# A two-layer hybrid transformer block on 8 cores: modulation in bf16, steps placed anew, and squares added in pairs on GpSimd

## The chip, the cores and the metric

The kernel runs on all 8 NeuronCores of one Trainium2 chip. Each core runs the same program on its own 4 of the 32 samples; there is no exchange between cores. The time is that of the slowest core, in microseconds of device time. Engines are named as the profile names them: PE is TensorE (PEld its weight loads), DVE is VectorE, ACT is ScalarE, POOL is GpSimd, SP is SyncE, which here only issues DMAs.

## What is computed

Two layers over latent tokens (2048 per sample, width 1024) and a context prefix (256 per sample). Cut to what matters:

```python
for l in range(2):
    m = silu(c) @ w_mod[l] + b_mod[l]        # (B, 6*1024): shift, scale, gate, twice; c_ctx gives those of the context
    h = rms_norm(x, norm1_g[l]) * (1 + sc1) + sh1
    q, k, v, cu, pu = split(h @ w_in[l])
    attn = window_attention(rope(q), rope(k), v, k_ctx, v_ctx, sink[l])   # keys within +-128, all context keys
    mix = concat([attn, conv_module(cu), pool_mixer(pu)])
    x = x + g1 * (mix @ w_out[l])
    h2 = rms_norm(x, norm2_g[l]) * (1 + sc2) + sh2
    g, u = split(h2 @ w_ffn_in[l])
    x = x + g2 * ((silu(g) * u) @ w_ffn_out[l])
    # the context prefix goes through the same, but in the last layer only its keys and values are made
return rms_norm(x, final_g)
```

`rms_norm(x) = x / sqrt(mean(x*x) + eps) * g`. All inputs and the output are fp32.

## The kernel before

**Tiles and steps.** Tokens lie along the free axis, 512 to a tile, and the 1024 channels are 8 chunks of 128 partitions. A core has 34 tiles: 18 in layer 0 (the first two are context) and 16 in layer 1. Four tiles are in work at once. In step `s`, tile `f = s` goes through the feed-forward part, `a = s + 1` through attention, convolution, pooling and the output projection, `p = s + 2` through the input projection, and `n = s + 3` through its first norm.

**The order.** `slot_steps(s)` writes one step as 60 places `h[0]` to `h[59]`, each a list of small items, such as `("FU", f, ch, part)`, 8 matmuls of the up projection. `STEPS` is all of them in a row, and every engine walks the same list in order and does what of each item is its own. Where an item stands in the list is thus its place in the queue of every engine. The feed-forward matmuls stand first in each place: `FU` (22 chunks, 2 halves) in places 0 to 43, `FD`, the down projection (8 outputs, 2 halves of 11 matmuls), in 44 to 59. Everything else is dealt out between them.

**Items that the change touches.** `M` is a piece of the modulation (256 columns of `w_mod`, 16 matmuls with 5 right-hand columns); the first 20 pieces of layer 0 take fp32 weights straight from six staging buffers `stg`. `cw` casts a weight piece from the same buffers. `H`, `K`, `V`, `U`, `Q` are the input projection. `S`, `PV`, `nm`, `tr` are scores, values, normalising and transposing of one query block; POOL masks the scores of the outermost keys. `T` and `Y` are the window sums of pooling (POOL, DVE), `C` the convolution on PE, fed by the DMA `hs`; `LN`, `LR`, `LE`, `L3`, `L4` its LayerNorm; `W` is the output projection, 8 outputs; `fa` the final scaling, `so` the store, `xn` and `xw` the loads of activations.

**The norms.** Each of the kinds N1 (before the input projection), N2 (before the feed-forward), FN (final) and KN (context keys of layer 1) has four `sq` items. ACT squares two chunks into a bf16 buffer, and the `st` item of PE adds both chunks over the partitions with a matrix of ones, two matmuls of 512 columns (line 679). After the fourth, ACT takes Ln (`rs`) and Exp (`re`), and `ap` applies norm and modulation on DVE and ACT.

**Waits.** An engine's counter is raised after an item, and whoever needs the item waits for the count. `FD`'s first outputs wait until both readers of their PSUM bank are done, through `dv_t["FU"]`, although the tile of the first half is last read by the operation that raises `dv_g`.

Of the kernel before, what the change touches and what calls it, by code (L numbers as in the profile page):

```python
# [12 lines left out]
S = 2048  # L13
# [176 lines left out]
def slot_steps(s):  # L190
    h = [[] for _ in range(60)]
    f, a, p, n = s, s + 1, s + 2, s + 3
    if s == -3:
        h[40] += [("xn", 0), ("s0",)] + [("M", 0, m) for m in range(8)]
        h[59] += [("cw", 0), ("cw", 1), ("cw", 2)]
    if s == -2:
        h[0] += [("H", 0, 0, 1), ("H", 0, 0, 0), ("cw", 3)]
        h[1] += [("K", 0), ("V", 0), ("cw", 4)]
        h[2] += [("H", 0, 1, 1), ("H", 0, 1, 0), ("cw", 5)]
        h[3] += [("cs",)]  # L200
    if s == -1:
# [65 lines left out]
    if 0 <= n < NTILE:  # L267
        n0 = 49 if s in LATE else 35
# [119 lines left out]
STG = [x for x in STEPS if x[0] == "cw" or (x[0] == "M" and x[1] == 0 and x[2] < 20)]  # L388
# [42 lines left out]
def mm_count(x):  # L431
    return {"M": 16, "st": 2, "H": 8, "K": 8, "KK": 8, "V": 32, "KW": 32, "U": 8, "Q": 8, "S": 2, "PV": 8, "tr": 4, "C": 32, "LN": 4,
# [17 lines left out]
def build_program():  # L450
# [63 lines left out]
    nv = [sb("nv%d" % i, [128, TT], F32) for i in range(2)]  # L514
    t1 = sb("t1", [128, 2, TT], F32)
# [28 lines left out]
    with contextlib.ExitStack() as st:  # L544
# [7 lines left out]
        po_mask, po_T, po_halo, po_self = (sem(n) for n in ("po_mask", "po_T", "po_halo", "po_self"))  # L552
# [12 lines left out]
        dv_cw, dv_cf, ac_cf = sem("dv_cw"), sem("dv_cf"), sem("ac_cf")  # L565
# [57 lines left out]
        def _(e):  # L623
# [29 lines left out]
            for x in STEPS:  # L653
                t = x[0]
                if t == "M":
                    l, p = x[1], x[2]
                    if x in STG_N:
                        w, cT = stg[STG_N[x] % 6], cTs
                        e.wait_ge(dm_stg[STG_N[x] % 6], 16 * (STG_N[x] // 6 + 1))
                        e.wait_ge(ac_const, 1)  # L660
# [821 lines left out]
```

## Time and profile before

| what | value |
|---|---|
| median of 4 runs | 6963.92 us (6593.13 to 7188.25) |
| the profiled execution | 6581.63 us, span 6580.0 us |
| spans of the cores | 6533.8 to 6580.0 us |
| granted clock of TensorE, mean of a core | 0.967 to 0.974 |
| PE busy | 6159.2 us (94%) |
| DVE busy | 2962.9 us (45%) |
| ACT busy | 2530.3 us (38%) |
| POOL busy | 558.1 us (8%) |
| DMA | 1162.01 MB, mean 177 GB/s |

"Busy" counts the time in which an engine works on at least one instruction. Matmuls overlap: one of 512 columns is shown at about 380 ns, while the next starts 216 ns after it. A busy PE is therefore not a PE at its limit, and the distance between the starts tells its pace. "Granted clock" is the share of full speed that the throttle left. The first tile's feed-forward begins at 333 us; the head before it computes the modulation of layer 0 and fills the pipeline.

### The profile page before, as it was taken

Reading aid. Unit: us, or ns where it says so; the run is one execution under the profiler, and the core shown is the slowest. Engines: PE = TensorE matmul, PEld = TensorE weight load, DVE = VectorE, ACT = ScalarE, POOL = GpSimd, SP = SyncE. Lnnn points to the kernel's source line nnn. Section 1 sums busy time; section 2 is a strip of 40 time slices with the busy share of each in tenths; the row PEclk is TensorE's granted clock in tenths of the full one; section 3 lists DMA queues with packets and bytes.
Section 4 is the critical chain, followed back from the end, with each engine's and each line's share of the span. In section 5 each row is a group of like instructions: output and inputs, shape, how many; then the busy total and the mean of one; then the engine's idle time right before and its main releaser. Section 6 shows DMA issues by size and latency. Waiting matters only on the chain.

```text
span 6580.0 us, 109733 instructions; the slowest of 8 cores (6533.8 to 6580.0 us)
## 1 busy us (share of the span) xinstructions
PE 6159.2 (94%) x35388; PEld 2812.7 (43%) x35388; DVE 2962.9 (45%) x4544; ACT 2530.3 (38%) x3313; POOL 558.1 (8%) x659
## 2 busy tenths in 40 slices
PE   6769999999999999999999999999999999999998
PEld 4524444444444444444444444444444444444443
DVE  2244444444444444444444445444445444444543
ACT  2233333433344333344443443344334334443332
POOL 0000110011101100000000110000100000001100
PEclk9679999999999999999999999999999999999999
DMA  7498666666666566645544555444455554454444
GB/s 221 138 248 230 182 183 195 192 177 191 190 197 196 186 194 194 194 159 178 171 163 168 178 172 172 156 155 164 157 167 170 176 170 140 167 163 159 158 148 145
DMA packets 256511, 1162.01 MB, mean 177 GB/s; under 512 B 34672, under 2 KB 87152, under 8 KB 175344
## 3 DMA queue, kind: packets, MB, share of 16 engines
q1 hardware_dynamic: 249024, 1111.88, 51.8%
q0 software_dynamic: 6960, 43.13, 4.6%
q8 instruction: 328, 5.37, 0.3%
q14 instruction: 199, 1.63, 0.1%
HBM read 1052.92 MB, written 117.96 MB: 178 GB/s over the span
## 4 chain that ended last, share of the span: by engine, by line
PE 79%; DVE 5%; issue 5%; DMA 4%; ACT 4%; SPq 1%; POOL 1%; DVEq 0%; ACTq 0%; POOLq 0%
PE fb L650 32%; PE fb L826 17%; PE sp L650 9%; PE sp L803 7%; PE sp L730 3%; PE sp L755 3%; DMA sring<-wb 3%; PE sp L679 2%; PE fb L669 2%; PE sp L778 2%; ACT sq L857 1%; DVE nv L1057 1%; SPq L1419 1%; DVE xw L1065 1%; DVE cva L1153 1%
## 5 line engine op out<-in xcount | busy, mean ns | idle before, releaser
L650 PE MATMUL fb<-xmF,fring 128*128 128x512 bf16 x11968 | 2807.5, 380 | 23.2 <-ACT fring L965 12.7
L650 PEld LDWEIGHTS fb<-xmF,fring 128*128 128x128 bf16 x11968 | 1108.4, 98 | 1328.6 <-issue 145.9
L826 PE MATMUL fb<-actb,fring 128*128 128x512 bf16 x5984 | 1371.7, 387 | 93.8 <-DVE actb L1206 92.0
L826 PEld LDWEIGHTS fb<-actb,fring 128*128 128x128 bf16 x5984 | 590.9, 99 | 838.5 <-issue 178.4
L934 ACT ACTIVATE PT<-sp 128x1024 bf16<-128x1024 f32 x640 | 655.8, 1025 | 549.0 <-PE sp L730 543.8
L972 ACT ACTIVATE fs<-fb 128x512 f32<-128x512 f32 x748 | 445.9, 596 | 1052.2 <-PE fb L650 1048.0
L1203 DVE SCALAR_TENSOR_TENSOR fs<-fs,fb 128x512 f32<-128x512 f32 x748 | 512.1, 685 | 721.5 <-ACT fs L972 719.5
L650 PE MATMUL sp<-xmP,sring 128*128 128x512 bf16 x3008 | 712.5, 391 | 52.7 <-DMA sring<-wb 38.6
L1206 DVE TENSOR_TENSOR actb<-fb,fs 128x512 bf16<-128x512 f32 x748 | 517.5, 692 | 420.2 <-PE fb L650 392.0
L857 ACT ACTIVATE sq<-xw 128x1024 bf16<-128x1024 f32 x200 | 209.2, 1053 | 965.8 <-DVE xw L1196 922.4
L1214 DVE SCALAR_TENSOR_TENSOR xw<-fb,modT,xw 128x512 f32<-128x512 f32 x272 | 204.2, 751 | 632.4 <-PE fb L826 632.4
L650 PEld LDWEIGHTS sp<-xmP,sring 128*128 128x128 bf16 x3008 | 301.0, 100 | 436.1 <-issue 107.2
L1196 DVE SCALAR_TENSOR_TENSOR xw<-sp,modT,xw 128x512 f32<-128x512 f32 x272 | 204.2, 751 | 500.5 <-PE sp L803 498.6
L1263 POOL TENSOR_SCALAR_AFFINE_SELECT PT<-PT 128x1024 bf16<-128x1024 bf16 x240 | 270.4, 1126 | 1721.9 <-ACT PT L934 1721.9
L679 PE MATMUL sp<-sq,ones 128*128 128x512 bf16 x688 | 211.4, 391 | 133.2 <-ACT sq L857 103.1
L803 PE MATMUL sp<-q,sring 128*128 128x512 bf16 x1088 | 282.1, 382 | 15.7 <-DVE mix L1163 10.1
L803 PE MATMUL sp<-mix,sring 128*128 128x512 bf16 x1088 | 281.3, 381 | 0.0
L884 ACT ACTIVATE xmP<-nv,modT 128x512 bf16<-128x512 f32 x288 | 199.7, 723 | 193.2 <-DVE nv L1057 192.5
L884 ACT ACTIVATE xmF<-nv,modT 128x512 bf16<-128x512 f32 x272 | 188.1, 722 | 189.3 <-DVE nv L1057 189.1
L1057 DVE SCALAR_TENSOR_TENSOR nv<-xn,A,rs 128x512 f32<-128x512 f32 x288 | 203.4, 747 | 42.7 <-ACT xmP L884 24.5
L1106 DVE TENSOR_TENSOR t<-sp,cst 128x1024 f32<-128x1024 f32 x64 | 78.4, 1224 | 282.8 <-PE sp L650 282.8
L1057 DVE SCALAR_TENSOR_TENSOR nv<-xw,A,rs 128x512 f32<-128x512 f32 x272 | 191.9, 747 | 23.1 <-ACT xmF L884 17.9
(116 smaller groups left out, 4180.4 us busy)
## 6 DMA issues: line engine op xcount, KB each, us to landing
fring<-wb SPq DMA_DIRECT2D x363, 1024.0 KB, 6.1
fring<-wb SPq DMA_DIRECT2D x270, 704.0 KB, 4.9
sring<-wb SPq DMA_DIRECT2D x332, 512.0 KB, 4.5
xn<-xT SPq DMA_DIRECT2D x36, 1024.0 KB, 11.1
xw<-xT SPq DMA_DIRECT2D x36, 1024.0 KB, 13.1
xs<-xw SPq DMA_DIRECT2D x36, 1024.0 KB, 10.6
xn<-xs SPq DMA_DIRECT2D x36, 1024.0 KB, 9.0
hs<-hb SPq DMA_DIRECT2D x512, 67.5 KB, 2.8
```

Source lines behind the costliest of these rows:

```text
L650: r = e.matmul(dst, w[:, k, c0:c0 + 128], xm[:, k, :], start=(k == 0), stop=(k == 7))
L679: r = e.matmul(bk(b), ones[:, :], u[:, h, :], start=(cc == 0 and h == 0), stop=(cc == 3 and h == 1))
L803: r = e.matmul(bk((1, 3, 0)[oc % 3]), w[:, k, hf * 128:(hf + 1) * 128], rhs, start=(k == 0), stop=(k == 7))
L826: r = e.matmul(fbank[o % 4][:, :], w[:, k * 128:(k + 1) * 128], actb[:, k, :], start=(k == 0), stop=(k == KF - 1))
L857: e.activation(out=sq[n % 2][:, :, :], in_=src[:, 2 * cc:2 * cc + 2, :], func=AF.Square).then_inc(ac_t["sq"], 1)
L884: e.activation(out=dst[:, c, :], in_=nv[(NTH[x] - 1) % 2][:, :], func=AF.Identity, bias=modT[:, l, sh0 + c, j:j + 1], scale=1.0).then_inc( ...
L934: e.activation(out=PT[(n - 1) % 3][:].rearrange("p g h q -> p g (h q)"), in_=spair[0][:, :, :], func=AF.Exp, scale=0.125).then_inc(ac_t["S ...
L972: e.activation(out=fs[(n - 1) % 3][:, :], in_=fbank[2 * (ch % 2)][:, :], func=AF.Tanh, scale=0.5).then_inc(ac_t["FU"], 1)
L1057: e.scalar_tensor_tensor(out=nv[n % 2][:, :], in0=src[:, c, :], scalar=A12[:, l, which, j, c:c + 1], in1=rs[RS_OF[kind]][:, :], op0=ALU.mu ...
L1203: e.scalar_tensor_tensor(out=u[:, :], in0=u[:, :], scalar=1.0, in1=fbank[2 * (ch % 2)][:, :], op0=ALU.add, op1=ALU.mult).then_inc(dv_g, 1)
L1206: e.tensor_tensor(out=actb[:, ch, :], in0=fbank[2 * (ch % 2) + 1][:, :], in1=u[:, :], op=ALU.mult).then_inc(dv_t["FU"], 1)
L1263: e.affine_select(out=u, in_=u, pattern=[[0, 8], [-m, 128]], compare_op=ALU.is_ge, fill=0.0, base=0, channel_multiplier=m).then_inc(po_mas ...
```

## The change

1. The first 20 modulation pieces are cast to bf16 before use: items `cm`, even pieces on DVE, odd ones on ACT, into two buffers `wmb`. PE reads those. The fp32 copy of the condition, `cTs`, is gone.
2. ACT writes the squares in fp32 (`sqf`, laid over the buffer `hs` of the convolution's input); POOL adds the two chunks and writes bf16 (`sqb`); PE does one ones matmul per `st` item instead of two.
3. Items move. The last `st` of FN, `rs` and `re` go from place 0 to place 1, behind K and V. U comes before the second H. `fa` is one chunk per place from place 4. Query blocks 1 to 3, N1's squares and the LayerNorm chain (`LR`, `LE`) come one place earlier, L3 and L4 stay.
4. `FD` of outputs 0 and 2 waits for `dv_g` instead of `dv_t["FU"]`.
5. The DMAs `hs` also wait for POOL's adds, as `sqf` shares their buffer.

```diff
     if s == -3:
-        h[40] += [("xn", 0), ("s0",)] + [("M", 0, m) for m in range(8)]
+        h[40] += [("xn", 0), ("s0",), ("cm", 0)]
+        for m in range(8):
+            h[40] += [("cm", m + 1)] if m < 7 else []
+            h[40] += [("M", 0, m)]
...
-        h[0] += [("sq", "FN", f - 1, 3), ("st", "FN", f - 1, 3), ("rs", "FN", f - 1), ("re", "FN", f - 1)]
+        h[0] += [("sq", "FN", f - 1, 3)]
         for c in range(8):
-            h[6 + c // 2] += [("fa", f - 1, c)]
+            h[4 + c] += [("fa", f - 1, c)]
...
-            s0 = (7, 19, 25, 31)[qb]
+            s0 = (7, 18, 24, 30)[qb]
...
-        n0 = 49 if s in LATE else 35
+        n0 = 49 if s in LATE else 34
...
-    lr = 18 if s in KV_SLOT else 39
+    lr = 18 if s in KV_SLOT else 38
...
-                    e.wait_ge(ac_t["sq"], NTH["sq", kind, i, cc])
-                    u = sq[(NTH["sq", kind, i, cc] - 1) % 2]
-                    for h in range(2):
-                        r = e.matmul(bk(b), ones[:, :], u[:, h, :], start=(cc == 0 and h == 0), stop=(cc == 3 and h == 1))
+                    e.wait_ge(po_sq, NTH["sq", kind, i, cc])
+                    u = sqb[(NTH["sq", kind, i, cc] - 1) % 2]
+                    r = e.matmul(bk(b), ones[:, :], u[:, :], start=(cc == 0), stop=(cc == 3))
...
                     if o < 4:
-                        e.wait_ge(dv_t["FU"], NTH["FU", i, 20 + o // 2, 1] // 2)
+                        e.wait_ge(dv_t["FU"] if o % 2 else dv_g, NTH["FU", i, 20 + o // 2, 1] // 2)
...
                     if n >= 2:
-                        e.wait_ge(pe_t["st"], n - 1)
-                    e.activation(out=sq[n % 2][:, :, :], in_=src[:, 2 * cc:2 * cc + 2, :], func=AF.Square).then_inc(ac_t["sq"], 1)
+                        e.wait_ge(po_sq, n - 1)
+                    if C_BEFORE[x]:
+                        e.wait_ge(pe_t["C"], C_BEFORE[x])
+                    e.activation(out=sqf[n % 2][:, :, :], in_=src[:, 2 * cc:2 * cc + 2, :], func=AF.Square).then_inc(ac_t["sq"], 1)
...
+                elif t == "cm" and x[1] % 2 == 0:
+                    cm_ready(e, x)
+                    e.tensor_copy(out=wmb[0][:], in_=stg[STG_N[x] % 6][:]).then_inc(dv_cm, 1)
...
+                elif t == "sq":
+                    n = NTH[x] - 1
+                    e.wait_ge(ac_t["sq"], n + 1)
+                    if n >= 2:
+                        e.wait_ge(pe_t["st"], n - 1)
+                    e.tensor_tensor(out=sqb[n % 2][:, :], in0=sqf[n % 2][:, 0, :], in1=sqf[n % 2][:, 1, :], op=ALU.add).then_inc(po_sq, 1)
...
+                    e.wait_ge(po_sq, SQ_BEFORE[x])
```

Where the rows stand now. First DVE at the very start of the program, behind the constant `dg`, before:

```order
13 L1000 TENSOR_TENSOR dg_92<-eye_32_74,spt_66 128x2048 x2
14 L1016 TENSOR_SCALAR modT_69<-fb,spt_66 128x5 x16
15 L1023 TENSOR_SCALAR A_28_70<-modT_69 128x8 x5
16 L1029 TENSOR_TENSOR A_28_70<-A_28_70,spt_66 128x8 x5
17 L1057 SCALAR_TENSOR_TENSOR nv_58_100<-xn_43,A_28_70,rs_56_98 128x512
```

The same place in the changed kernel (`wmb` is the cast piece, `modT` the modulation, `A` its scale, `nv` the first norm of tile 0):

```order
13 L1022 TENSOR_TENSOR dg_91<-eye_32_74,spt_66 128x2048 x2
14 L1055 CAST wmb_82_124<-stg_76_118 128x2048
15 L1038 TENSOR_SCALAR modT_69<-fb,spt_66 128x5 x2
16 L1055 CAST wmb_82_124<-stg_78_120 128x2048
17 L1038 TENSOR_SCALAR modT_69<-fb,spt_66 128x5 x4
18 L1055 CAST wmb_82_124<-stg_80_122 128x2048
19 L1038 TENSOR_SCALAR modT_69<-fb,spt_66 128x5 x4
20 L1055 CAST wmb_82_124<-stg_76_118 128x2048
21 L1038 TENSOR_SCALAR modT_69<-fb,spt_66 128x5 x6
22 L1045 TENSOR_SCALAR A_28_70<-modT_69 128x8 x5
```

Four casts now stand between the constants and the scale; the other four are on ACT. Second, PE in a step of layer 0, from the down projection's second output (`fb<-actb`) on, with N2's ones matmuls (`ones`) and the output projection (`q` and `mix`), before:

```order
848 L826 MATMUL fb<-actb_87,fring_39_81 128x512 x11
849 L679 MATMUL sp<-sq_54_96,ones_64 128x512 x2
850 L803 MATMUL sp<-q_4_46,sring_40_82 128x512 x4
851 L803 MATMUL sp<-mix_88,sring_40_82 128x512 x4
852 L803 MATMUL sp<-q_4_46,sring_40_82 128x512 x4
853 L803 MATMUL sp<-mix_88,sring_40_82 128x512 x4
854 L826 MATMUL fb<-actb_87,fring_39_81 128x512 x11
855 L679 MATMUL sp<-sq_55_97,ones_64 128x512 x2
```

and in the changed kernel:

```order
848 L844 MATMUL fb<-actb_86,fring_38_80 128x512 x11
849 L697 MATMUL sp<-sqb_61_103,ones_64 128x512
850 L821 MATMUL sp<-q_4_46,sring_39_81 128x512 x4
851 L821 MATMUL sp<-mix_87,sring_39_81 128x512 x4
852 L821 MATMUL sp<-q_4_46,sring_39_81 128x512 x4
853 L821 MATMUL sp<-mix_87,sring_39_81 128x512 x4
854 L844 MATMUL fb<-actb_86,fring_38_80 128x512 x11
855 L697 MATMUL sp<-sqb_62_104,ones_64 128x512
```

The places are the same; one of the two ones matmuls is gone and the input is POOL's sum `sqb`. Third, PE where a step of layer 1 begins, behind the last of the down projection; `sp<-xmP` is the input projection, before:

```order
3294 L826 MATMUL fb<-actb_87,fring_39_81 128x512 x22
3295 L650 MATMUL fb<-xmF_86,fring_37_79 128x512 x8
3296 L679 MATMUL sp<-sq_55_97,ones_64 128x512 x2
3297 L650 MATMUL sp<-xmP_85,sring_41_83 128x512 x16
3298 L650 MATMUL fb<-xmF_86,fring_37_79 128x512 x8
3299 L650 MATMUL sp<-xmP_85,sring_42_84 128x512 x8
3300 L702 MATMUL sp<-sring_42_84,xmP_85 128x128 x32
3301 L650 MATMUL fb<-xmF_86,fring_37_79 128x512 x8
```

and in the changed kernel:

```order
3294 L844 MATMUL fb<-actb_86,fring_38_80 128x512 x22
3295 L670 MATMUL fb<-xmF_85,fring_36_78 128x512 x8
3296 L670 MATMUL sp<-xmP_84,sring_40_82 128x512 x16
3297 L670 MATMUL fb<-xmF_85,fring_36_78 128x512 x8
3298 L670 MATMUL sp<-xmP_84,sring_41_83 128x512 x8
3299 L720 MATMUL sp<-sring_41_83,xmP_84 128x128 x32
3300 L697 MATMUL sp<-sqb_62_104,ones_64 128x512
3301 L670 MATMUL fb<-xmF_85,fring_36_78 128x512 x8
```

The ones matmul of FN's fourth pair has moved behind H, an `FU` group, K and V.

## Rows read from the trace of the kernel before

**Rows 1.** The page, part 1: busy us (share of the span) xinstructions
```profile
PE 6159.2 (94%) x35388; PEld 2812.7 (43%) x35388; DVE 2962.9 (45%) x4544; ACT 2530.3 (38%) x3313; POOL 558.1 (8%) x659
```

**Rows 2.** Timeline, FD's start: start us, us, engine, line, operation, count [idle before <-releaser]
```profile
1593.27 7.07 PE L650 MATMUL fb<-xmF,fring 128*128 128x512 bf16 x32
1597.43 0.69 DVE L1150 TENSOR_TENSOR cva<-cva,um 128x512 f32<-128x512 f32 x1 [3.70 <-ACT ur L950]
1603.16 2.53 PE L826 MATMUL fb<-actb,fring 128*128 128x512 bf16 x11 [2.82 <-DVE actb L1206]
...
1423.85 4.44 PE L826 MATMUL fb<-actb,fring 128*128 128x512 bf16 x12 [3.17 <-DVE actb L1206]
```

**Rows 3.** Waits of PE, total us, times, longest: whole span, then 3829 to 6104
```profile
PE sp L679 <- ACT sq L857: 103.1, 76, 3.1
PE fb L826 <- DVE actb L1206: 92.0, 33, 5.2
...
PE sp L679 <- ACT sq L857: 66.9, 49, 3.1
...
PE sp L755 <- POOL PT L1263: 17.2, 9, 2.2
```

**Rows 4.** Windows, line 669 (modulation) alone: us, PE busy, PEld busy, clock, DMA share, GB/s
```profile
33.70:90.00 56.30, 54.61 (x256) 54.85 (x256) 1.00 0.60 199
171.30:276.60 105.30, 75.87 (x384) 75.31 (x384) 0.55 0.54 169
```

**Rows 5.** Timeline around N1's ones matmuls, a step of layer 0
```profile
1584.23 1.09 POOL L1263 TENSOR_SCALAR_AFFINE_SELECT PT<-PT 128x1024 bf16<-128x1024 bf16 x1 [5.73 <-ACT PT L934]
...
1585.20 0.59 PE L679 MATMUL sp<-sq,ones 128*128 128x512 bf16 x2
...
1591.03 1.07 ACT L857 ACTIVATE sq<-xn 128x1024 bf16<-128x1024 f32 x1
...
1592.43 0.55 PE L669 MATMUL sp<-cTb,sring 128*128 128x5 bf16 x16
```

**Rows 6.** Groups by line, casts of 128x2048: count | busy us, mean ns | idle before
```profile
L1039 DVE CAST sring<-stg 128x2048 bf16<-128x2048 f32 x10 | 12.1, 1223 | 16.9 <-PE sp L650 11.0 <-DMA wb<-sring 6.0
L965 ACT CAST fring<-ffs 128x2048 bf16<-128x2048 f32 x11 | 20.8, 1898 | 14.4 <-DMA ffs<-wbig 10.7 <-PE fb L650 3.2 <-issue 0.4
```

**Rows 7.** DMA from 0 to 143 us (40 slices of 3.6 us), and tile 1's first matmul
```profile
GB/s 84 97 118 104 111 244 320 323 351 341 312 328 360 181 254 110 183 142 151 170 128 204 89 245 50 284 9 127 203 335 269 297 238 289 275 361 288 306 278 325
DMA packets 5555, 31.77 MB, mean 222 GB/s; under 512 B 868, under 2 KB 1150, under 8 KB 2349
...
142.54 7.95 PE L650 MATMUL sp<-xmP,sring 128*128 128x512 bf16 x24 [13.52 <-DMA sring<-wb]
```

**Rows 8.** Ones matmuls by line; POOL's fp32 add: ns min/median/max
```profile
L679 PE MATMUL sp<-sq,ones 128*128 128x512 bf16 x688 | 211.4, 391 | 133.2 <-ACT sq L857 103.1 <-DVE dg L1000 30.1
...
L1285 POOL TENSOR_TENSOR pT<-pT x36: 606/1038/1305, 165.6 to 6231.0; 128x512 f32<-128x512 f32 x32, 128x256 f32<-128x256 f32 x4
```

**Rows 9.** Timeline of N2's second pair of squares, a step of layer 0
```profile
1611.68 2.54 PE L826 MATMUL fb<-actb,fring 128*128 128x512 bf16 x11
1611.95 0.75 DVE L1196 SCALAR_TENSOR_TENSOR xw<-sp,modT,xw 128x512 f32<-128x512 f32 x1 [0.83 <-PE sp L803]
1612.85 1.06 ACT L857 ACTIVATE sq<-xw 128x1024 bf16<-128x1024 f32 x1 [10.02 <-DVE xw L1196]
...
1614.06 0.59 PE L679 MATMUL sp<-sq,ones 128*128 128x512 bf16 x2
```

**Rows 10.** Timeline of PE, FN's second and fourth pair, a step of layer 1
```profile
4761.44 0.59 PE L679 MATMUL sp<-sq,ones 128*128 128x512 bf16 x2 [1.24 <-ACT sq L857]
4761.88 9.66 PE L826 MATMUL fb<-actb,fring 128*128 128x512 bf16 x44
...
4782.73 0.62 PE L679 MATMUL sp<-sq,ones 128*128 128x512 bf16 x2 [3.12 <-ACT sq L857]
4783.16 5.30 PE L650 MATMUL sp<-xmP,sring 128*128 128x512 bf16 x16
```

More of the change, by code:

```diff
@@ L226, in slot_steps @@
             h[1] += [("K", p), ("V", p)]
-            h[2] += [("H", p, 1, 1), ("H", p, 1, 0)]
-        h[3] += [("U", p, 0), ("U", p, 1), ("halo", p)]
+            h[2] += [("U", p, 0), ("U", p, 1)]
+            h[3] += [("H", p, 1, 1), ("H", p, 1, 0)]
+        h[3] += [("halo", p)]
         h[4] += [("Q", p, 0, 1), ("Q", p, 0, 0)]
@@ L235, in slot_steps @@
             h[7] += [("cst", p + 1)]
-    elif p == NTILE:
+    if 0 <= f - 1 < NTILE and layer(f - 1) == 1:
+        h[1] += [("st", "FN", f - 1, 3), ("rs", "FN", f - 1), ("re", "FN", f - 1)]
+    if p == NTILE:
         h[1] += [("hs", p - 1)]
     if 0 <= a < NTILE:
-        h[41 if a == 1 else 12] += [("xw", a)]
+        h[41 if a == 1 else 14] += [("xw", a)]
         for qb in range(4):
-            s0 = (7, 19, 25, 31)[qb]
+            s0 = (7, 18, 24, 30)[qb]
             nk = len(key_blocks(a, qb))
@@ L387 @@
 FFN_LOADS = [sum(1 for k in range(n % 3, n + 1, 3) if k >= NSTG) for n in range(len(FFN))]
-STG = [x for x in STEPS if x[0] == "cw" or (x[0] == "M" and x[1] == 0 and x[2] < 20)]
+STG = [x for x in STEPS if x[0] in ("cw", "cm")]
 STG_N = {x: j for j, x in enumerate(STG)}
@@ L514, in build_program @@
     nv = [sb("nv%d" % i, [128, TT], F32) for i in range(2)]
+    sqf = [sb("sqf%d" % i, [128, 2, TT], F32, at=place["hs"] + 4096 * i) for i in range(2)]
+    sqb = [sb("sqb%d" % i, [128, TT], BF16) for i in range(2)]
     t1 = sb("t1", [128, 2, TT], F32)
@@ L525, in build_program @@
         (place["actb"], place["actb"] + 8192, place["fring0"], place["fring1"], place["fring2"], place["xmF"]))]
+    wmb = [sb("wmb%d" % i, [128, 8, 256], BF16, at=a) for i, a in enumerate((place["actb"] + 16384, place["fs0"]))]
     ffs = [sb("ffs%d" % i, [128, PCOLS], F32, at=place[n]) for i, n in enumerate(("xw1", "xn", "actb"))]
@@ L604, in consumed, with cm_ready @@
             y = STG[j]
-            e.wait_ge(dv_cw if y[0] == "cw" else pe_t["M"], NTH[y])
+            if y[0] == "cw":
+                e.wait_ge(dv_cw, NTH[y])
+            else:
+                e.wait_ge(ac_cm if y[1] % 2 else dv_cm, y[1] // 2 + 1)
+        def cm_ready(e, x):
+            j, p = STG_N[x], x[1]
+            e.wait_ge(dm_stg[j % 6], 16 * (j // 6 + 1))
+            if p >= 2:
+                e.wait_ge(pe_t["M"], NTH["M", 0, p - 2])
         def mbank(x):
-            return fbank[x[2] % 4][:, :] if x in STG_N else bk(2)
+            return fbank[x[2] % 4][:, :] if x[1] == 0 and x[2] < 20 else bk(2)
         def x_source(i):
@@ L656, in _ @@
                     l, p = x[1], x[2]
[L657 to L660, printed above, removed]
+                    e.wait_ge(ac_const, 1)
+                    if l == 0 and p < 20:
+                        w = wmb[p % 2]
+                        e.wait_ge(ac_cm if p % 2 else dv_cm, p // 2 + 1)
                         if p >= 4:
@@ L668, in _ @@
                         for k in range(8):
-                            r = e.matmul(mbank(x)[:, j * 8:j * 8 + 5], w[:, k, j * 128:(j + 1) * 128], cT[:, k, :], start=(k == 0), stop=(k == 7))
+                            r = e.matmul(mbank(x)[:, j * 8:j * 8 + 5], w[:, k, j * 128:(j + 1) * 128], cTb[:, k, :], start=(k == 0), stop=(k == 7))
                     r.then_inc(pe_t["M"], 1)
@@ L960, in _ @@
                     e.activation(out=mix[:, 2 + c, :], in_=bk(c), func=AF.Copy, scale=sps(layer(i), 134 + c)).then_inc(ac_t["PL"], 1)
+                elif t == "cm" and x[1] % 2 == 1:
+                    cm_ready(e, x)
+                    e.copy(out=wmb[1][:], in_=stg[STG_N[x] % 6][:]).then_inc(ac_cm, 1)
                 elif t == "cf":
```

35 lines of the change are left out of this document (18 added, 17 removed).

## The prediction, made before the changed kernel was run

> **What bounds the kernel now.** I read the page first. TensorE (PE) is busy 94% of the 6580.0 us span [rows 1]. Its line of 40 slices is low only at the start. So there are two regimes: a head of some 330 us, in which PE waits or runs slow matmuls, and 34 steps in which nearly every gap of PE is lost time. In the steps 32 matmuls of 512 columns take 7.07 us, less 0.38 us that one is shown for: 6.69 / 31 = 0.216 us from start to start [rows 2]. The waits of PE come next [rows 3]: for the squares (ACT to the ones matmuls) 103.1 us in 76 waits, for `actb` (DVE to the down projection) 92.0 us in 33. In the stretch 3829 to 6104 us, twelve steps of layer 1, the first alone is 66.9 us in 49. Then the head: with the modulation alone PE is busy 54.6 of 56.3 us in one stretch and 75.9 of 105.3 us in another, the latter at a mean granted clock of 0.55 [rows 4].
>
> The sum is made against the profiled execution, 6581.63 us, 1.6 us over its span. It is next to the lowest of the four runs shown (6593.13); their median, 6963.92, is 5.8% above it. The forecast is for an execution like the profiled one.
>
> **The head: modulation in bf16.** Before, each of the first 20 pieces is 32 passes of PE; the same size in bf16 took 0.55 us for 16 matmuls [rows 5]. Each piece now needs a cast of 128x2048: 1.23 us on DVE and 1.90 on ACT, from the casts of weights already there [rows 6]; they alternate. In the first stretch PE then stops being the bound, and DMA becomes it. By the first matmul of tile 1 at 142.54 us the queues had moved 31.77 MB; the first five slices of 3.6 us move 1.8 MB, and where the queues are full a slice shows about 325 GB/s [rows 7]. The rest takes 29.9 / 0.325 = 92 us: 18 + 92 = 110 us, say 112. That is -30 us. Bounds: -20 if loads queue badly, -38 if half of what is counted is not needed yet. In the second stretch 105.3 - 75.9 = 29.4 us are not modulation. Twelve pieces of 0.55 us make 6.6, and 6 casts of each kind make 18.8 if none is hidden: 36 to 55 us. The loads (nine of 1 MB, 2 MB of `xw`) need about as long, so I take 55: -50 us (bounds -35, -69). The adds on POOL lie open in this head (about six exposed steps of 1.25 us, derived below): +7. **Head: -73 us (-48 to -100).**
>
> **Half of the ones matmuls.** 688 become 344 [rows 8]: -344 x 0.216 = **-74 us**. All lie in PE's stream, so this is fully on the path.
>
> **The add on POOL.** It stands between Square and the ones matmul. For `N2` (the norm after the output projection) read [rows 9]: W's last matmul makes way for the down projection at 1611.68, DVE adds the residual 1611.95 to 1612.70, ACT squares 1612.85 to 1613.91, and the ones matmul starts at 1614.06. The only cover is 11 matmuls of the down projection, 1611.68 + 11 x 0.216 = 1614.06: the chain ends just as the cover does. The order rows show the place unchanged. The new piece: 0.13 us from ACT to POOL (estimated like the 0.15 us from DVE's end to ACT's start, 1612.70 to 1612.85), an add, and some 0.1 us back. An fp32 add of 128x512 on POOL takes 1.04 us at the median and 1.30 beside DVE work [rows 8]. So each of the four waits grows from nothing to 0.13 + 1.04 + 0.1, about 1.25 us (bounds 1.0, if bf16 output is cheaper, and 1.5). 4 x 33 x 1.25 = **+165 us**. What is queued behind each ones matmul is the next pair of W and the next 11 of the down projection, so nothing absorbs it.
>
> The Trainium skill ("GPSIMD Engine Reference", section 3.1, Elementwise — side-by-side cycle accounting) speaks against this move: it puts a two-input fp32 add on GpSimd at about twice VectorE's time and keeps elementwise work on VectorE. Its 4497 ns for 2048 elements is, as an estimate, 1.12 us for 512; this trace's 1.04 us is near, and by the page's figure the 132 waits would cost 11 us more.
>
> For `N1` (two tiles ahead) the squares are off an input long loaded, but POOL's mask goes first [rows 5]. Mask 1584.23 to 1585.32, then the add to 1586.4, so the first ones matmul slips from 1585.20 by about 1.35 us (the new order pulls the stretch half a step earlier, the mask with it). The last hangs on a transpose, ACT's copy of it and a square that now ends at 1592.10, with M's 0.55 us from 1592.43 between it and the ones matmul; M moves behind, the add comes in: 1.2 us late. With five key blocks 2.55 us per tile, with four (one tile in four) 1.0: 2.2 x 31 = **+68 us** (+40 to +95). The two steps that redo context keys have four tight squares more: **+6**. `FN`, layer 1 only: the first square follows `N2`'s last (+0.3), the second and third hang on ACT's queue and already wait, the second 1.24 us [rows 10], so each gets +1.2 with nothing to cover it: 16 x 2.7 = **+43**.
>
> **The steps moved.** (a) The fourth `FN` matmul stood at a step's start, 3.12 us idle, after which 16 matmuls took 5.30 us instead of 16 x 0.216 + 0.17 = 3.6, that is, eight ran at the lower of the clock's two levels [rows 10]. Now 24 matmuls of H and K, 32 short ones of V and two groups of FU come first, over 8 us; the chain with its add needs 5. 16 x -4.5 = **-72 us** (H's gate and `halo` wait for nothing new).
> (b) LayerNorm's chain one place earlier. Now DVE starts at 1597.43, when ACT's Ln and Exp are through, and works six `cva` operations before FU 20, and PE idles 2.82 us for `actb` [rows 2]. In other steps the clock dropped as well: 12 matmuls in 4.44 us, where 2.75 are normal, +1.7. With about 21 of 33 steps so, the place costs 92 + 6 + 21 x 1.7 + 5 = 139 us (6: the modelled end of a matmul, 0.17 each; 5: the second half's wait). After: the last `N1` matmul has 40 matmuls, 8.6 us, and M between it and the down projection; the chain needs 9.2: 4.4 us to Exp's end (the last `N1` pair starts at 1593.27 - 0.43 = 1592.84, DVE at 1597.43 less 0.17), 4.1 for `cva` (1603.16 less 0.15, less the two operations of FU 20, 1.47, less 1597.43), 0.7 for FU 20, of which the first operation now suffices, since only it reads the bank. Left: 0.2, and 1.05 for the second half. 33 x 1.25 = 41, so **-98 us** (-70 to -115).
> (c) The final scaling `fa`, one per group instead of pairs, from two groups earlier. DVE's backlog now delays Y, then POOL's T and mask, and PE waits for the mask 17.2 us in twelve steps, up to 2.2 us at a time [rows 3]. With the clock, which such a wait can drop (1.7 us), and a wait of like size for FU before it, the place costs some 3.5 us a step; I take 2.5 of them: **-40 us** (-15 to -55).
> (d) U before the second H: the piece loaded last is then H's, with the same 12 us of cover: nothing. If that cover fails, H waits for its load as U does now and then. K's and Q's places stay. `hs` waits on SP for adds that end a step earlier, `xw` two groups later is still loaded 30 groups before its use: nothing.
> (e) The last tile's end: one add, **+1**.
>
> **Sum.** -73 - 74 + 165 + 68 + 6 + 43 - 72 - 98 - 40 + 1 = -74 us: 6580.0 - 74 + 1.6 = **6508 us**, 1.1% less.
>
> **Rivals.**
> *A. The adds are covered.* If the squares start earlier than I think, or POOL's add is half as long, the waits of N2 and N1 vanish: 6508 - 165 - 68 = 6275. For it: the add could be cheaper with bf16 output. Against: the chain of [rows 9] has no slack. If half holds: 6390. 0.11.
> *B. The head hardly gains*, because DMA is full anyway and casts block the queues of DVE and ACT: -20 instead of -73: 6561. For it: the slices of 300 GB/s and more [rows 7]. Against: PE ran modulation for 130 us [rows 4]. 0.14.
> *C. Slower: the clock drops at the new waits.* Place: the four `N2` waits. Each drop costs 1.7 us [rows 2, 10]. If all 132 drop, +224: 6732, and 2% slower needs 121 of them. Against: waits of 3 us drop it, but the 1.24 us wait before an FN matmul was followed by full pace (44 matmuls in 9.66 us) [rows 10]. 0.07.
> The Trainium skill ("TensorE: Matmul & The Clock Gate", section HAM oscillation) tells of a kernel throttled anew at each wait between bursts; by that rule C is the outcome. The row of the 1.24 us wait does not show it.
> *D. The chain of LayerNorm is not freed*, since the later ones matmul pushes it back: (b) brings nothing, +98: 6606. For it: the last `N1` matmul becomes later by 2.5 us. Against: it also stands a group, 1.7 us, earlier, with M behind it. 0.08.
>
> **How the numbers follow.** My forecast 0.60, A 0.11, B 0.14, C 0.07, D 0.08. The forecast's own spread, from the bounds above, is 6430 to 6590. The range 6420 to 6615 takes in B and D and the edge of A. Faster by over 2% (about what a measurement of this kernel can tell) is below 6450: A and 0.07 of the forecast, 0.18. Slower is above 6712: C and a rest, 0.08. Within: 0.74.
>
> **What would show it.** First FU matmul near 260 us, not some 333. The wait of the ones matmuls for POOL: near 1.2 us, four times a step at `N2`, some 250 to 300 us in all; if it is under 100, A. At the down projection's start under 1.5 us instead of 3. No idle before the fourth FN matmul. The granted clock in the steps at 0.98 or above; below 0.95 means C. Layer 0's step near 180 us, layer 1's near 187. The forecast is wrong above all if POOL's add is far from 1.04 us or the cover at `N2` is not 11 matmuls.

## The result and the profile after

The changed kernel takes 1.0245 times as long as the kernel before, 95% interval [1.0193, 1.0296]: its lowest run is 6736.96 us, against 6578.71 for the kernel before. It is slower, but whether by more than 2% the interval leaves open. The forecast was 6508 us, 1.1% less than before, with a range that ended at 6615. In many executions of any of these kernels the cores of one die or of both ran at a lower granted clock and up to some 15% longer, so that times, spans and rows below are those of undisturbed cores (core 0 in the changed kernel), except the part of the page just below and the rows of e5 and e12, in whose profiled executions both dies were disturbed.

The view of the cores, and part 1 of the page (of a core of die 1):

```profile
die 0 (median of its cores): 6723.6 us, clock 0.974
die 1 (median of its cores): 6887.6 us, clock 0.939
```

```profile
PE 6203.1 (90%) x34724; PEld 2717.1 (39%) x34724; DVE 2995.2 (43%) x4554; ACT 2541.4 (37%) x3322; POOL 1004.2 (15%) x1003
```

Against [rows 1] POOL's busy time has grown by 446 us, nearly all of it 344 adds of 1.265 us (435 us). The waits of PE on core 0 say where the time went (engine, line, releaser: us in all, times, longest):

```profile
PE sp L697 <- POOL sqb L1266: 392.7, 260, 3.7
PE sp L670 <- DMA sring<-wb: 50.5, 19, 13.9
PE fb L844 <- DVE actb L1231: 40.5, 33, 5.4
...
PE sp L821 <- issue: 19.6, 97, 0.4
```

In [rows 3] the ones matmuls waited 103.1 us for ScalarE. Now they wait 392.7 us for POOL. The wait at the down projection's start has gone from 92.0 to 40.5 us, as forecast (41). The fourth row is new: 97 times W starts 0.2 us late behind a ones matmul. The add itself, in the view of its line (ns min/median/max):

```profile
L1266 POOL TENSOR_TENSOR sqb<-sqf x344: 1249/1265/3306, 12.3 to 6715.8; 128x512 bf16<-128x512 f32 x172
```

The timeline of `N2`'s second pair, the place of [rows 9] (start, us, engine, line, operation, count, [idle before <-releaser]):

```profile
1605.21 2.54 PE L844 MATMUL fb<-actb,fring 128*128 128x512 bf16 x11
...
1606.43 1.06 ACT L876 ACTIVATE sqf<-xw 128x1024 f32<-128x1024 f32 x1 [10.08 <-DVE xw L1221]
1607.70 1.25 POOL L1266 TENSOR_TENSOR sqb<-sqf 128x512 bf16<-128x512 f32 x1 [21.29 <-ACT sqf L876]
1609.10 0.38 PE L697 MATMUL sp<-sqb,ones 128*128 128x512 bf16 x1 [1.36 <-POOL sqb L1266]
1609.73 1.02 PE L821 MATMUL sp<-q,sring 128*128 128x512 bf16 x4 [0.26 <-issue]
1610.59 1.03 PE L821 MATMUL sp<-mix,sring 128*128 128x512 bf16 x4
```

Without a wait the ones matmul would start at 1605.21 + 11 x 0.216 = 1607.59. It starts 1.51 us later. ScalarE ends at 1607.49; the hand-over to POOL takes 0.21, the add 1.25, the hand-over to PE 0.15. Then W starts 0.63 us after the ones matmul instead of 0.216. `FN` in layer 1, PE only: one tile at the place of [rows 10], then part of the next:

```profile
4843.99 0.38 PE L697 MATMUL sp<-sqb,ones 128*128 128x512 bf16 x1 [1.36 <-POOL sqb L1266]
4845.21 0.38 PE L697 MATMUL sp<-sqb,ones 128*128 128x512 bf16 x1 [0.84 <-POOL sqb L1266]
4845.70 11.32 PE L844 MATMUL fb<-actb,fring 128*128 128x512 bf16 x44
4859.80 0.59 PE L697 MATMUL sp<-sqb,ones 128*128 128x512 bf16 x1 [2.79 <-POOL sqb L1266]
4860.18 10.93 PE L844 MATMUL fb<-actb,fring 128*128 128x512 bf16 x44
4873.90 0.38 PE L697 MATMUL sp<-sqb,ones 128*128 128x512 bf16 x1 [2.78 <-POOL sqb L1266]
4874.24 4.91 PE L844 MATMUL fb<-actb,fring 128*128 128x512 bf16 x22
...
4889.40 0.38 PE L697 MATMUL sp<-sqb,ones 128*128 128x512 bf16 x1
...
5041.33 9.66 PE L844 MATMUL fb<-actb,fring 128*128 128x512 bf16 x44
...
5054.11 11.22 PE L844 MATMUL fb<-actb,fring 128*128 128x512 bf16 x44
...
5068.50 6.13 PE L844 MATMUL fb<-actb,fring 128*128 128x512 bf16 x22
```

`FN`'s second and third ones matmul wait 2.8 us each. The fourth, at 4889.40, no longer waits. The groups behind them are slower in places: 44 matmuls take 11.32, 10.93 or 11.22 us, where 44 took 9.66 in [rows 10], and 22 take 6.13 us instead of 4.91. In such a group some matmuls run at the lower of the clock's two levels (a single one is shown at 0.59 us instead of 0.38). The length of the wait alone does not decide it. In layer 1 on this core 21 of 28 groups behind a wait of 2.8 us are slower, the one at 4874.24 is not. Of 15 groups behind the two short waits in a row, here 1.36 and 0.84 us with a single matmul between, three are slower, the one at 4845.70 among them. The place (b) of the prediction, FD's start, and then the end of the head:

```profile
1595.89 2.53 PE L844 MATMUL fb<-actb,fring 128*128 128x512 bf16 x11 [0.25 <-DVE fs L1228]
...
1599.38 2.53 PE L844 MATMUL fb<-actb,fring 128*128 128x512 bf16 x11 [0.96 <-DVE actb L1231]
```

```profile
259.51 0.59 PE L697 MATMUL sp<-sqb,ones 128*128 128x512 bf16 x1 [3.73 <-POOL sqb L1266]
260.06 1.86 PE L821 MATMUL sp<-q,sring 128*128 128x512 bf16 x4
...
283.00 3.57 PE L670 MATMUL fb<-xmF,fring 128*128 128x512 bf16 x8 [12.59 <-ACT fring L987]
```

Here 0.25 and 0.96 us of idle time stand for the 2.82 of [rows 2], and no clock is lost. The first tile's feed-forward starts at 283 us, where it was 333. Just before, the ones matmuls of `N2`'s first tile wait 3.7 us four times, and the four matmuls of W behind one take 1.86 us instead of 1.02.

### The profile page after: what moved, and what is told of

It is laid out like the page before. It is cut to its first block, busy times and chain, and to the rows that moved or that the text cites. A ratio compares the mean times of both kernels' runs of the same rounds, so it can differ in the third digit from the quotient of the medians.

```text
span 6904.2 us, 109862 instructions; the slowest of 8 cores (6711.8 to 6904.2 us)
## 1 busy us (share of the span) xinstructions
PE 6203.1 (90%) x34724; PEld 2717.1 (39%) x34724; DVE 2995.2 (43%) x4554; ACT 2541.4 (37%) x3322; POOL 1004.2 (15%) x1003
## 4 chain that ended last, share of the span: by engine, by line
PE 66%; DMA 8%; ACT 6%; DVE 6%; issue 5%; POOL 5%; SPq 3%; ACTq 0%; DVEq 0%; POOLq 0%
PE fb L670 30%; PE fb L844 11%; PE sp L670 9%; PE sp L821 7%; POOL sqb L1266 5%; ACT sqf L876 3%; PE sp L748 3%; PE sp L773 2%; DMA sring<-wb 2%; DMA fring<-wb 2%; DMA yT<-xw 2%; SPq L1451 1%; DVE xw L1221 1%; PE sp L697 1%; PE sp L796 1%
## 5 line engine op out<-in xcount | busy, mean ns | idle before, releaser
L670 PE MATMUL fb<-xmF,fring 128*128 128x512 bf16 x11968 | 2917.6, 392 | 28.0 <-DMA fring<-wb 13.3
L670 PEld LDWEIGHTS fb<-xmF,fring 128*128 128x128 bf16 x11968 | 1129.2, 100 | 1403.1 <-issue 472.6
L844 PE MATMUL fb<-actb,fring 128*128 128x512 bf16 x5984 | 1429.5, 397 | 55.3 <-DVE actb L1231 34.6
L1266 POOL TENSOR_TENSOR sqb<-sqf 128x512 bf16<-128x512 f32 x344 | 440.9, 1290 | 2464.4 <-ACT sqf L876 2464.2
L876 ACT ACTIVATE sqf<-xw 128x1024 f32<-128x1024 f32 x200 | 209.1, 1052 | 1128.0 <-DVE xw L1221 1074.2
L697 PE MATMUL sp<-sqb,ones 128*128 128x512 bf16 x344 | 139.2, 405 | 381.2 <-POOL sqb L1266 363.2
L697 PEld LDWEIGHTS sp<-sqb,ones 128*128 128x128 bf16 x344 | 33.4, 97 | 497.2 <-issue 495.2
```

What stands on the lines that cost most here:

```text
L670: r = e.matmul(dst, w[:, k, c0:c0 + 128], xm[:, k, :], start=(k == 0), stop=(k == 7))
L844: r = e.matmul(fbank[o % 4][:, :], w[:, k * 128:(k + 1) * 128], actb[:, k, :], start=(k == 0), stop=(k == KF - 1))
L876: e.activation(out=sqf[n % 2][:, :, :], in_=src[:, 2 * cc:2 * cc + 2, :], func=AF.Square).then_inc(ac_t["sq"], 1)
L1266: e.tensor_tensor(out=sqb[n % 2][:, :], in0=sqf[n % 2][:, 0, :], in1=sqf[n % 2][:, 1, :], op=ALU.add).then_inc(po_sq, 1)
```

## The experiments

The theory after the result: the moved steps and the bf16 modulation gave about what they should, and the pair adds took it all back and more, by waits of the ones matmuls and the clock behind them. Rivals: the moves or the head brought little; the adds cost by something other than the wait. "Lowest" is the lowest time of a run. Where no ratio is given, the spans of cores are. The kernel before had lowest times of 6571 to 6579 us beside them.

| kernel | lowest us | ratio to before |
|---|---|---|
| changed kernel | 6737.0 | 1.0245 [1.0193, 1.0296] |
| e1, no pair add | 6342.8 | 0.9656 [0.9628, 0.9684] |
| e2, pair add alone | 7016.6, on die 0 at a clock of 0.950 | spans of die 1, at 0.962: 6940 to 6968 |
| e3, head alone | 6508.8 | 0.9903 [0.9874, 0.9931] |
| e4, moves alone | 6413.5 | spans 6374 to 6421 |
| e5, all three norms covered | 6286.9 | 0.9575 [0.9534, 0.9616] |
| e9, N2 covered | 6566.0 | 1.0000 [0.9947, 1.0053] |
| e11, FN covered | 6602.2 | spans 6575 to 6627 |
| e6, one ones matmul, no add | 6336.2 | 0.9639 [0.9584, 0.9693] |
| e10, no add, covered | 6289.5 | 0.9589 [0.9532, 0.9646] |
| e8, add on VectorE | 6575.1 | 1.0007 [0.9984, 1.0030] |
| e12, bf16 squares, add on POOL | - | spans 6689 to 6739 |

**The three parts apart.** The changed kernel without the pair add (the add on POOL and its waits are gone too, and ACT squares in bf16 again; the edit shows PE's part):

```diff
-                    e.wait_ge(po_sq, NTH["sq", kind, i, cc])
-                    u = sqb[(NTH["sq", kind, i, cc] - 1) % 2]
-                    r = e.matmul(bk(b), ones[:, :], u[:, :], start=(cc == 0), stop=(cc == 3))
+                    e.wait_ge(ac_t["sq"], NTH["sq", kind, i, cc])
+                    u = sq[(NTH["sq", kind, i, cc] - 1) % 2]
+                    for h in range(2):
+                        r = e.matmul(bk(b), ones[:, :], u[:, h, :], start=(cc == 0 and h == 0), stop=(cc == 3 and h == 1))
```

> The changed kernel with the norms as before: ACT squares in bf16, two ones matmuls per pair, no add on POOL. Head and moved steps stay. My theory (the add's latency on PE's path costs more than the halved ones matmuls give): about 6375 us against 6736 for the changed kernel, so some 360 us less, and about 3% below the kernel before. Rival (the moved steps or the head cost the time, the add is near what was reckoned, 250 us less the 74 of the ones matmuls): 6550 us, no gain over the kernel before.

And the kernel before with one part each: the pair add as in the change (e2), the `cm` casts and bf16 pieces `M` alone (e3), the new places of `slot_steps` and the wait on `dv_g` alone (e4).

> The kernel before with the pair add alone: fp32 squares, POOL's add, one ones matmul; no step moved, modulation in fp32. My theory: +350 us or more, 6930 us, since FN's fourth pair keeps its place at a step's start and waits 1.5 us more too. Rival (the add costs what was reckoned): +210 us, 6790.

> The kernel before with the bf16 modulation alone (casts on DVE and ACT, one bf16 copy of the condition). The forecast's own head without the adds: -80 us, 6500. What the trace of the changed kernel suggests, with its head 50 us shorter and about 15 us lost to adds there: -60 us, and tile 0's first FU matmul near 270 us.

> The kernel before with the steps placed as in the changed one and the down projection's weaker wait; fp32 modulation, two ones matmuls, no add. Forecast's terms: FN's fourth pair -72, LayerNorm's chain -98, final scaling -40: -210 us, 6370. Rival (the moves bring little): under -80 us, above 6500, with the down projection's start waiting 3 us a step as before.

Against 6571.5 us, the lowest of before on that chip: head 6508.8 - 6571.5 = -63, moves -158. The pair add costs 6737.0 - 6342.8 = +394 on top of both. Alone it costs about as much: the longest span of die 1 in e2's lowest execution is 6957.3 us, 386 above 6571.5. The three add up: -63 - 158 + 394 = +173, and 6737.0 - 6571.5 is 165 (158 against the 6578.7 on its own chip). The waits of PE, first of e1 (core 2), then of e2 (core 5) and of e4 (core 2), whole span; then e4 from 3829 to 6104 us:

```profile
PE sp L698 <- ACT sq L875: 58.3, 61, 2.2
```

```profile
PE sp L681 <- POOL sqb L1245: 447.8, 276, 4.9
```

```profile
PE sp L683 <- ACT sq L861: 59.4, 66, 2.2
PE fb L830 <- DVE actb L1210: 39.9, 33, 5.2
...
PE sp L759 <- POOL PT L1267: 7.2, 9, 1.5
```

With the add 393 us of waits stand where 58 stand without: 335 of the 394 us. The rest is about what the clock took, by an estimate from the mean granted clocks: 0.975 over 6730.5 us on the changed kernel's core 0, 168 us short of full speed, against 0.981 over 6330.2 us on e1's core 2, 120 us short. In e4 the waits for squares and for `actb` are down from [rows 3] by 44 and 52 us, the wait for the mask in the twelve steps only from 17.2 to 7.2.

**Is it the wait, and where?** If the adds cost by waiting, more work between a square and its ones matmul must give the time back with every add still there:

```diff
-            h[46 + c] += [("st", "N2", a, c)]
+            h[47 + c] += [("st", "N2", a, c)]
...
-            h[n0 + c] += [("sq", "N1", n, c)]
+            h[n0 + c - (s not in LATE)] += [("sq", "N1", n, c)]
...
-                h[49 + 4 * c] += [("st", "FN", f, c)]
+                h[51 + 4 * c] += [("st", "FN", f, c)]
```

> The changed kernel with the same adds on POOL, but more work on TensorE between a square and the ones matmul that reads its sum: N2's one pair of W groups later, FN's one FD pair later, N1's squares one place earlier. Theory (the 400 us that the pair adds brought are waits of the ones matmuls for POOL, and the lower clock behind them): these waits go, and the time falls from 6740 to between 6300 and 6345, at or below the kernel with two ones matmuls and no add (6343). Rival (adds on POOL cost by something other than the wait, such as slower VectorE work beside them): the time stays above 6450 although the waits on POOL's line fall to under 60 us.

e9 has the first of the three edits alone, e11 the third.

> The changed kernel with only N2's ones matmuls put one pair of W groups later; N1, FN and KN as they are. Prices N2's part alone. Theory: N2 has 33 tiles with some 7 us of loss each before and about 1 us after, so 6740 - 33 x 6 = 6540 (6510 to 6570), and the W groups run at the higher clock. Rival (the time is lost at FN and N1 and the waits at N2 are short against it): above 6640.

> The changed kernel with only FN's three ones matmuls put one FD pair later. Theory: FN's two long waits (2.95 us each), the first (1.0) and the lower clock in the FD groups behind them (about 2.5 us) cost some 9 us in each of 16 tiles, so 6740 - 145 = 6595 (6570 to 6630). Rival (the clock drop and the waits come back at the next wait, N1's or the FD start's): 6660 or more.

e5 takes 6286.9 us, 450 below the changed kernel and 4.25% below the one before. Waits of PE in e5, e9 and e11 (core 2 each); then the timeline of `N2` in e5 and of `FN` in e11:

```profile
PE sp L697 <- POOL sqb L1266: 56.2, 22, 16.4
```

```profile
PE sp L697 <- POOL sqb L1266: 245.4, 127, 16.4
```

```profile
PE sp L697 <- POOL sqb L1266: 301.3, 217, 3.7
```

```profile
1549.80 2.54 PE L844 MATMUL fb<-actb,fring 128*128 128x512 bf16 x10
1552.17 0.38 PE L697 MATMUL sp<-sqb,ones 128*128 128x512 bf16 x1
1552.38 1.03 PE L821 MATMUL sp<-q,sring 128*128 128x512 bf16 x4
```

```profile
4794.51 9.66 PE L844 MATMUL fb<-actb,fring 128*128 128x512 bf16 x44
4804.01 0.38 PE L697 MATMUL sp<-sqb,ones 128*128 128x512 bf16 x1
4804.23 9.66 PE L844 MATMUL fb<-actb,fring 128*128 128x512 bf16 x44
```

At these places the waits are gone, W follows the ones matmul after 0.21 us, and the 44 matmuls run at full pace again. The waits of the ones matmuls can be told apart by norm, as they run in the order of the list (us in all, without the program's first one; core 2, but core 0 of the changed kernel and core 3 of e5):

| norm | e1 | changed | e9 | e11 | e5 | e8, below |
|---|---|---|---|---|---|---|
| N2 | 8.8 | 192.7 | 3.6 | 192.8 | 3.5 | 112.0 |
| N1 | 9.3 | 94.7 | 97.2 | 94.1 | 21.9 | 52.1 |
| FN | 39.3 | 100.1 | 123.2 | 9.2 | 9.2 | 69.6 |
| KN | 0.7 | 5.1 | 5.1 | 5.1 | 5.1 | 3.4 |

Each cover takes away the waits of its own norm. `N2`'s gives 171 us, less than my 200; its order puts `FN`'s first ones matmul ahead of `N2`'s last, and 23 us of wait go over to `FN`. `FN`'s gives 135, or 8.4 per tile of layer 1; its cores show a granted clock of 0.979 to 0.981, the changed kernel's 0.971 to 0.976. The other 144 us of e5 were not run apart: `N1`'s waits fall by 73 us, the 23 at `FN` come back, and the rest is not told apart. `KN`'s waits stay as they were.

**What is half of the ones matmuls worth?** Without the add, one ones matmul in place of two; the second chunk of each pair is left out of the norms' sums:

```diff
-                    for h in range(2):
-                        r = e.matmul(bk(b), ones[:, :], u[:, h, :], start=(cc == 0 and h == 0), stop=(cc == 3 and h == 1))
+                    r = e.matmul(bk(b), ones[:, :], u[:, 0, :], start=(cc == 0), stop=(cc == 3))
```

> The changed kernel with squares in bf16, no add on POOL, and one ones matmul that reads only the first chunk of each pair: the second chunk of each pair is left out of the norms' sums. Against the kernel with two ones matmuls (6343) it prices what removing the second one is worth by itself. By the sum of the prediction 344 x 0.216 = 74 us: 6270. Rival (the W group behind a single ones matmul starts 0.36 us later than behind two, three times in each of 33 tiles, and where the ones matmul waits for its square the second one's time is not saved in full): -36 or less, 6305 to 6345.

And e10, the cover of e5 on top of e1 (two ones matmuls, no add):

> The kernel with the later ones matmuls and earlier N1 squares of the covered version (6287 with the adds), but squares in bf16, no add on POOL and two ones matmuls. It prices the pair add where nothing waits for it. By the prediction's term the second ones matmuls cost 344 x 0.216 = 74 us: 6340 to 6360. Rival (the cover alone is the gain, since it also takes away the 58 us for which the ones matmuls of the uncovered version without adds wait for ScalarE's squares, and the second matmul costs little): 6343 - 58 = 6285, within 15 us of the covered version with adds.

e6 takes 6336.2 us against 6342.8: 7 us, inside the intervals, not 74. The timelines of `N2` in e1 and then in e6 show why:

```profile
1534.56 0.59 PE L698 MATMUL sp<-sq,ones 128*128 128x512 bf16 x2
1535.10 1.02 PE L822 MATMUL sp<-q,sring 128*128 128x512 bf16 x4
```

```profile
1537.36 0.38 PE L697 MATMUL sp<-sq,ones 128*128 128x512 bf16 x1
1537.90 1.02 PE L821 MATMUL sp<-q,sring 128*128 128x512 bf16 x4 [0.17 <-issue]
```

From the ones matmul's start to W's it is 0.54 us, with one matmul or with two. At this place, where the square ends just as its cover does, the second is free. Behind `FN`'s waits the next group starts 0.34 to 0.38 us after one ones matmul (4859.80 and 4873.90 above) and 0.44 after two [rows 10], so there the second costs under 0.1 us. Where the squares are long done it costs its 0.216 us: 0.43 us from the first to W in e10, where e5 above has 0.21. The wait for squares in e10 (core 2), and its `N2`:

```profile
PE sp L698 <- ACT sq L875: 15.2, 15, 2.2
...
1529.18 0.59 PE L698 MATMUL sp<-sq,ones 128*128 128x512 bf16 x2
1529.61 1.03 PE L822 MATMUL sp<-q,sring 128*128 128x512 bf16 x4
```

And yet e10 takes 6289.5 us and e5 6286.9, though e5 has 344 matmuls less. Of its 74 us, 25 go back in what waits for POOL are left: 56.2 us, of which the longest, 16.4, stands before the program's first ones matmul, where e10 waits 15.2 for squares. The granted clock is 0.980 in e5 and 0.983 in e10, 0.3% or 19 us; why it is lower is open, and so is where the other 30 us went. The pair add is thus worth nothing measurable even where most of it is hidden.

**The length of the add.** First on VectorE: the `sq` branch with its two waits leaves the list of POOL (-) and stands in that of DVE (+), at the same items:

```diff
-                    e.tensor_tensor(out=sqb[n % 2][:, :], in0=sqf[n % 2][:, 0, :], in1=sqf[n % 2][:, 1, :], op=ALU.add).then_inc(po_sq, 1)
...
+                    e.tensor_tensor(out=sqb[n % 2][:, :], in0=sqf[n % 2][:, 0, :], in1=sqf[n % 2][:, 1, :], op=ALU.add).then_inc(po_sq, 1)
```

> The changed kernel with the same pair add (fp32 halves, bf16 sum, same places) on VectorE instead of POOL. Theory (the loss is the length of the add, 1.265 us on POOL): VectorE's operations of 128x512 from fp32 take 0.6 to 0.75 us here, so each of some 330 exposed adds shrinks by about 0.55 us, and with the clock that comes back the time falls to 6500 to 6620. Rival (VectorE works its list in order and has evictions queued ahead, so that the add starts later than it did on POOL): 6740 or more, with the waits of the ones matmuls as long as before or longer.

Then on POOL with squares in bf16, which the add then reads:

```diff
-                    e.activation(out=sqf[n % 2][:, :, :], in_=src[:, 2 * cc:2 * cc + 2, :], func=AF.Square).then_inc(ac_t["sq"], 1)
+                    e.activation(out=sq[n % 2][:, :, :], in_=src[:, 2 * cc:2 * cc + 2, :], func=AF.Square).then_inc(ac_t["sq"], 1)
```

> The changed kernel with the squares written in bf16 in place of fp32 before the same add on POOL: the sum rounds twice, all else is the same. It tells whether the add's length comes from its fp32 operands. Theory: the add goes by element, not by byte, and stays at 1.25 to 1.30 us, the time within 15 us of the changed kernel (6740). Rival (fp32 operands make it long): the add falls towards 1.04 us, and with 260 exposed adds the time falls by 55 us or more, to 6685 or below.

The groups of e8 and PE's wait in it, then the add in e12 (ns min/median/max):

```profile
L1061 DVE TENSOR_TENSOR sqb<-sqf 128x512 bf16<-128x512 f32 x344 | 237.4, 691 | 502.4 <-ACT sqf L876 502.4
```

```profile
PE sp L697 <- DVE sqb L1061: 268.9, 258, 31.7
```

```profile
L1266 POOL TENSOR_TENSOR sqb<-sq x344: 1140/1152/3295, 12.7 to 7470.3; 128x512 bf16<-128x512 bf16 x172
```

VectorE does the add in 0.69 us, and e8 takes 6575.1 us, 162 less. The add is 1.265 - 0.691 = 0.574 us shorter in 260 exposed places, 149 us. The waits fall as much: e8's are 237.2 us without the 31.7 at the program's start. So the price of the pair add follows its length, and VectorE's queue adds nothing that shows. The 232 us that stay against e1 are the price of 0.69 us and the two hand-overs, in front of and behind the add. With bf16 squares POOL's add is 0.11 us shorter, not the 0.2 of the rival and not nothing either: 260 x 0.11 = 29 us should show. The spans, 6689 to 6739 with a median of 6714, against 6704 to 6759 with a median of 6726, show 12. That is too little for either expectation to win in full; the operands' width is a small part of the length.

## Why the prediction was wrong

| part | forecast | measured | by |
|---|---|---|---|
| head, without adds | -80 | -63 | e3 |
| moves (a) to (c) | -72 - 98 - 40 = -210 | -158 | e4 |
| pair adds, all terms | -74 + 165 + 68 + 6 + 43 + 7 + 1 = +216 | +394 | changed kernel less e1 |
| sum | -74 | +165 | |

**The step that failed is the pair add**, 178 us of the 239 between forecast and measurement. The waits came where it put them: no cover at `N2`, a wait in front of each ones matmul, `FN` without slack. Two of its terms were wrong in kind, the 74 us that the halved matmuls should give back and the clock at `FN`, put at nothing. The others were too small:

- *The add's 1.04 us.* It takes 1.265. I took the median of a line whose adds write fp32 and vary in form, and kept 1.30 as the value "beside DVE work". The row of the timeline also gives 0.21 + 0.15 us for the two hand-overs, where I had 0.13 + 0.1. The delay at `N2` is 1.51 us, just above my bound of 1.5: 132 x 0.26 = 34 us. The Trainium skill ("GPSIMD Engine Reference", section 3.1, Elementwise — side-by-side cycle accounting) led to an estimate of 1.12 us; the row is above it too. Its ratio of about two is 1.83 here, and its advice to keep elementwise work on VectorE is borne out by e8's 162 us.
- *The -74 us of the ones matmuls*, "fully on the path". At `N2` they bring nothing (e1 against e6, 0.54 us either way), behind a wait at `FN` under 0.1 us each. In e6 they brought 7 us. W's late start in the changed kernel, 97 rows, is the same fact.
- *`FN`'s +43.* I gave its waits 1.2 us more each and no clock. Two of them are 2.8 us long, and the groups behind most of these lose another 1.1 to 1.7 us. e11 prices the whole place at 135 us. Before, it had cost 0.35 + 1.24 + 1.01 = 2.6 us a tile, 42 in all (the two rows below the list and [rows 10]), so it grew by some 93, 50 more than forecast.
- *`N1`'s +68.* Its waits grew from 9.3 us in e1 to 94.7, by 85, 17 more than forecast.
- *The head's +7.* `N2` of the first tile waits 3.73 us four times with W at the lower level between; the feed-forward starts at 283 us, where e3 and e5 have 268 and 266: some 16, 9 more than forecast.

The two waits of `FN` in the kernel before that [rows 10] does not show:

```profile
4750.12 0.59 PE L679 MATMUL sp<-sq,ones 128*128 128x512 bf16 x2 [0.35 <-ACT sq L857]
...
4772.55 0.59 PE L679 MATMUL sp<-sq,ones 128*128 128x512 bf16 x2 [1.01 <-ACT sq L857]
```

The five points make 34 + 67 + 50 + 17 + 9 = 177 of the 178 us. That it comes out so near is chance, as a single term is hardly good to 10 us.

**The moves** came 52 us short. (a) and (b) show as forecast: the fourth `FN` wait is gone, and `actb` waits 40 us, as the 41 of the sum. The term (c), -40, was the weakest: the mask's waits in the twelve steps fell from 17.2 to 7.2 us, a third of what (c) wanted with all that hung on it. It was not run apart, so how the 52 divide is open.

**The head** gave 63 of 80, within its bounds.

**Rivals.** A (the adds are covered) did not happen, though e5 shows that one group of cover would have brought it. B fell with e3, D with the 40.5 us. C, the clock at `N2`, did not come in the steps: at 97 of 99 such places on core 0 W runs at full pace behind the ones matmul, 4 matmuls in 1.02 us. Its mechanism came true where I had not priced it, at `FN`'s 2.8 us and in the head's 3.7. The Trainium skill ("TensorE: Matmul & The Clock Gate", section HAM oscillation) tells of a clock lost anew at each wait, but of waits some two to four times as long as the 1.36 us of `N2`, so that it did not speak for C there. Here the clock was lost behind 21 of 28 waits of 2.8 us and, without a long wait, at three of 15 pairs of short ones. The chances leaned the wrong way too: several errors of one sign in one chain were not in the range, since each bound was taken by itself.

## What to carry to other kernels

Before an operation is put into a chain that ends exactly when its cover ends, find the cover first: the same adds cost 394 us without and nothing measurable with one more group of matmuls ahead of them. A matmul removed where the engine waits, or where its input comes only just in time, need not save its time; see whether the next group starts earlier at all. And price a new link with the upper value of its nearest row plus both hand-overs, for when every place is exposed the error is multiplied by all of them, and waits of nearly 3 us brought the clock's price as well, here at three of four.

## What the runs showed of the hardware

- A two-input add of 128x512, fp32 to bf16: 1.265 us on POOL, 0.691 on VectorE; from bf16, 1.152 on POOL.
- From a ones matmul's start to the next group's: at `N2` 0.54 us with one or with two where the square ends just as its cover does (e6, e1); behind a wait at `FN` 0.34 to 0.38 with one, 0.44 with two; where the input is long there 0.21 with one (e5), 0.43 with two (e10).
- The granted clock fell to its lower level at 21 of 28 waits of 2.8 us, at three of 15 pairs of short waits with one matmul between (1.36 and 0.84 us in the rows above), and at 2 of 99 places of `N2`, neither of them among the 93 with a wait near 1.36 us (core 0 of the changed kernel).
- VectorE's own operations get longer while POOL adds. The `nv` group, first of the kernel before, then of the changed one, then of e8, where the adds are VectorE's own (core 2 each): 747 ns without adds on POOL, 792 with them. With bf16 squares (e12) it is 760. What it adds to the time does not show: e5, with it, takes no longer than e10, without.

```profile
L1057 DVE SCALAR_TENSOR_TENSOR nv<-xn,A,rs 128x512 f32<-128x512 f32 x288 | 203.4, 747 | 41.2 <-ACT xmP L884 24.5 <-ACT rs L868 16.4 <-issue 0.3
```

```profile
L1082 DVE SCALAR_TENSOR_TENSOR nv<-xn,A,rs 128x512 f32<-128x512 f32 x288 | 216.4, 792 | 42.6 <-ACT xmP L903 24.5 <-ACT rs L887 17.8 <-issue 0.3
```

```profile
L1088 DVE SCALAR_TENSOR_TENSOR nv<-xn,A,rs 128x512 f32<-128x512 f32 x288 | 203.3, 747 | 30.0 <-ACT xmP L903 24.9 <-ACT rs L887 4.7 <-issue 0.3
```
